# Gate products in two rounded parts, and a weight ring of 13 slots that grows later by 13

**Profile.** The page is one execution under the profiler, slowest core; times in us unless marked ns, Lnnn a source line. Parts: engine busy times, 40 slices in busy tenths (PEclk is TensorE's granted clock), DMA queues, the critical chain, the costliest instruction groups (busy, mean ns, idle before and its releaser), DMA issues.

```text
span 381.4 us, 5498 instructions; the slowest of 8 cores (376.4 to 381.4 us)
## 1 busy us (share of the span) xinstructions
PE 357.5 (94%) x2148; PEld 293.8 (77%) x2148; DVE 266.5 (70%) x471; ACT 177.8 (47%) x205; POOL 1.1 (0%) x13
## 2 busy tenths in 40 slices
PE   8999999999999999999999999798999999963992
PEld 8644544597879798888877989698998899962782
DVE  2587889889796989897979978515496310048893
ACT  4464318784838293838377971014311000052771
POOL 1000000000000000000000000000000000000000
PEclk9999999999999999999999999999999999996898
DMA  7999999998887398767419950999999999999701
GB/s 207 330 337 343 337 301 334 286 290 290 260 242 253 110 275 280 195 230 201 179 34 268 345 182 19 282 316 347 338 337 311 330 334 340 343 310 297 235 1 55
DMA packets 28280, 98.25 MB, mean 258 GB/s; under 512 B 3152, under 2 KB 4320, under 8 KB 28256
## 3 DMA queue, kind: packets, MB, share of 16 engines
q1 hardware_dynamic: 27936, 96.86, 79.1%
q10 hardware_dynamic: 320, 1.06, 1.0%
HBM read 97.37 MB, written 0.53 MB: 257 GB/s over the span
## 4 chain that ended last, share of the span: by engine, by line
PE 73%; DMA 15%; DVE 5%; ACT 5%; issue 1%; SPq 1%; ACTq 0%; DVEq 0%
PE psum L1148 20%; PE psum L1072 11%; PE psum L1126 7%; DMA ring<-in_out 7%; PE psum L1273 5%; DMA ring<-in_pg 5%; PE psum L1223 4%; PE psum L1111 4%; PE psum L1113 4%; PE psum L1112 4%; PE psum L1109 4%; PE psum L1264 3%; DMA h<-in_x 2%; PE psum L1306 2%; PE psum L1307 2%; PE psum L1308 2%
## 5 line engine op out<-in xcount | busy, mean ns | idle before, releaser
L1148 PEld LDWEIGHTS psum<-h_tail,ring 128*128 128x128 f32 x576 | 75.2, 189 | 6.1 <-issue 3.8
L1148 PE MATMUL psum<-h_tail,ring 128*128 128x143 f32 (+1 forms) x576 | 76.1, 285 | 0.0
L701 DVE SCALAR_TENSOR_TENSOR ring<-ring,c_row 128x1024 f32<-128x1024 f32 x45 | 53.4, 1220 | 6.4 <-DMA ring<-in_mod_first 3.9
L1072 PE MATMUL psum<-h,w_first 128*128 128x512 f32 x96 | 42.1, 594 | 0.5 <-ACT h L478 0.5
L1072 PEld LDWEIGHTS psum<-h,w_first 128*128 128x128 f32 x96 | 18.0, 190 | 22.4 <-issue 21.7
L764 DVE SCALAR_TENSOR_TENSOR bufs<-bufs,params 128x1024 f32<-128x1024 f32 x24 | 30.8, 1282 | 1.5 <-ACT bufs L532 1.0
L1111 PE MATMUL psum<-h_hi,w_hi 128*128 128x512 f32 x64 | 30.3, 474 | 0.7 <-ACT bufs L542 0.7
L1012 DVE TENSOR_TENSOR ring_lo<-ring,w_hi 128x1024 fp32r<-128x1024 f32 x11 | 12.9, 1220 | 25.7 <-ACT w_hi L629 25.7
L1126 PE MATMUL psum<-bufs,raw_g 128*128 128x512 f32 x64 | 29.7, 592 | 0.0
L1264 PE MATMUL psum<-H,ring 128*128 128x143 f32 (+3 forms) x208 | 25.3, 281 | 1.0 <-ACT H L609 0.7
L1264 PEld LDWEIGHTS psum<-H,ring 128*128 128x128 f32 x208 | 24.7, 189 | 1.6 <-issue 0.9
(11 more groups left out here) (165 smaller groups left out, 581.0 us busy)
## 6 DMA issues: line engine op xcount, KB each, us to landing
ring<-in_tok SPq DMA_DIRECT2D x36, 512.0 KB, 5.8
ring<-in_mod_late SPq DMA_DIRECT2D x29, 512.0 KB, 8.9
ring<-in_out SPq DMA_DIRECT2D x22, 512.0 KB, 18.8
ring<-in_mod_first SPq DMA_DIRECT2D x16, 512.0 KB, 18.0
ring<-in_pv SPq DMA_DIRECT2D x13, 512.0 KB, 18.8
ring<-in_pg SPq DMA_DIRECT2D x11, 512.0 KB, 19.6
more<-in_out SPq DMA_DIRECT2D x10, 512.0 KB, 15.5
h<-in_x SPq DMA_DIRECT2D x8, 512.0 KB, 16.0
```

Of the source, the lines that this page charges most:

```text
L701: nc.vector.scalar_tensor_tensor(out=slot(unit), in0=slot(unit), scalar=1.0, in1=c_row[:, :], op0=ALU.mult, op1=ALU.mult, accum_out=mods[: ...
L1072: ins_ = nc.tensor.matmul(psum[:, 2 * head + half, :], w_first[:, k, head * P:(head + 1) * P], h[:, k, cols], start=k == 0, stop=k == KB - 1)
L1148: ins_ = nc.tensor.matmul(psum[:, bank, 0:n], slot(unit)[:, k * P:(k + 1) * P], h_tail[:, k, ZN - n:], start=k == 0, stop=k == KB - 1)
```

**Timings so far.**

| what | value |
|---|---|
| time, median of 3 runs | 382.06 us (381.78 to 382.51) |
| the profiled execution: time, span of its slowest core | 383.68 us, 381.4 us |
| PE, DVE, ACT busy | 94%, 70%, 47% of the span |
| DMA | 98.25 MB, mean 258 GB/s |
| longest wait of the weight queue for a modulation of VectorE | 28.0 us |
| DMA from 228 to 232 us | 0 GB/s |
| TensorE idle before the last projection | 9.4 us |
| tanh of head 7 (ScalarE) starts | 222.14 us |

**Computes.**

```python
def rg_lru(x, w_a, b_a, w_x, b_x, lam):
    xh = x.reshape(bsz, s, LRU_HEADS, LRU_HEAD_DIM)
    r = jax.nn.sigmoid(jnp.einsum('bshi,hij->bshj', xh, w_a).reshape(bsz, s, width) + b_a)
    i = jax.nn.sigmoid(jnp.einsum('bshi,hij->bshj', xh, w_x).reshape(bsz, s, width) + b_x)
    log_a = -LRU_C * r * jax.nn.softplus(-lam)
    a, mult = jnp.exp(log_a), jnp.sqrt(-jnp.expm1(2.0 * log_a))
    u = mult * (i * x)
    # h_t = a_t * h_(t-1) + u_t, by associative scan
    return h

def even_mixer(h, ...):       # layer 0
    xa, ga, gb_post, gc_pre, v, gb = jnp.split(h @ w_in, EVEN_SPLITS, axis=-1)
    ya = rg_lru(causal_dwconv(xa, conv_w, conv_b), w_a, b_a, w_x, b_x, lam)
    yb = gb_post * causal_dwconv(gc_pre * v, sc_conv_w)
    return jnp.concatenate([ya * silu(ga), yb * silu(gb)], axis=-1) @ w_out

def odd_mixer(h, ...):        # layer 1
    v, g = jnp.split(h @ w_in, 2, axis=-1)
    # window means less v, per group: @ w_grp + b_grp, * scale * silu(g), @ w_out
```

**Change tried.** The gate weights and XC of heads 0 to 5 are split into a rounded part and a rest, and each gate product is three rounded matmuls. The ring starts with 13 slots; nine slots, and four that serve only up to unit pg 0, are added at unit out0 4. M and G have one buffer where they had two, and the rounded tiles of XC stand in the room of M_'s second half and of the old second G.

```diff
-RING = 14
-MORE = 5
+RING = 13
+MORE = 9
+EXTRA = 4
+ROUNDED = 6
...
-    FIRST_MORE = AT["tok", len(KINDS) * (HEADS - 1)]
+    FIRST_MORE = AT["out0", 4]
...
         if n == FIRST_MORE:
-            turns = [(RING + m, 0, None) for m in range(MORE)] + turns
+            turns = [(RING + m, 0, None) for m in range(MORE + EXTRA)] + turns
+        if n == AT["pg", 0]:
+            turns = [turn for turn in turns if turn[0] < RING + MORE]
...
-        XC, R, A, G = [buf(0), buf(1)], buf(2), A_[:, :], [gate_row[:, :], rstd_row[:, :]]
+        XC, R, A, G = [buf(0), buf(1)], buf(2), A_[:, :], gate_row[:, :]
         M = [M_[:, n, :] for n in range(2)]
-        H = M
+        xc_lo = M_rounded[:, 1, :]
...
+            def round_gates(i):
+
+                act.wait_ge(*gates_landed(i))
+                if i >= 2:
+                    act.wait_ge(i_full, i - 1)
+                nc.scalar.activation(g_hi[:, i % 2, :], raw_g[:, i % G_SLOTS, :], ACT.Copy).then_inc(g_hi_ready, 1)
...
+                if j < ROUNDED:
+                    act.wait_ge(tap_done, LEAD * (j + 1))
+                    if j:
+                        act.wait_ge(i_full, j)
+                    nc.scalar.activation(xc_hi[:, :], XC[j % 2], ACT.Copy).then_inc(xc_hi_ready, 1)
...
-                if j >= 2:
-                    act.wait_ge(ya_ready, j - 1)
-                elif j == 0:
+                if j:
+                    act.wait_ge(ya_ready, j)
+                else:
                     act.wait_ge(softplus_ready, 1)
-                nc.scalar.activation(M[j % 2], R, ACT.Tanh, scale=c8[:, 0, j:j + 1]).then_inc(th_ready, 1)
+                nc.scalar.activation(M[0], R, ACT.Tanh, scale=c8[:, 0, j:j + 1]).then_inc(th_ready, 1)
 
                 act.wait_ge(i_full, j + 1)
-                if j >= 2:
-                    act.wait_ge(scan_done, j - 1)
-                nc.scalar.activation(G[j % 2], banks(4), ACT.Sigmoid, bias=par("b_x", j)).then_inc(i_ready, 1)
+                if j:
+                    act.wait_ge(scan_done, j)
+                nc.scalar.activation(G, banks(4), ACT.Sigmoid, bias=par("b_x", j)).then_inc(i_ready, 1)
...
+            def conv_rest(i):
+
+                dve.wait_ge(xc_hi_ready, i + 1)
+                if i:
+                    dve.wait_ge(i_full, i)
+                nc.vector.tensor_tensor(xc_lo, XC[i % 2], xc_hi[:, :].bitcast(F32), ALU.subtract)\
+                  .then_inc(xc_lo_ready, 1)
...
                 short_conv(j)
+                if j < ROUNDED:
+                    conv_rest(j)
                 if j + 1 < HEADS:
                     edges(j + 1)
...
+                if j + 1 < ROUNDED:
+                    gate_rest(j + 1)
                 if j in ROUND_AT:
                     head_rest(ROUND_AT[j])
...
             def gate_product(which, i, full):
 
                 at = slice(which * P, (which + 1) * P)
-                pe.wait_ge(*gates_landed(i))
-                pe.wait_ge(tap_done, (CONV - 1) * (i + 1))
+                if i < ROUNDED:
+                    pe.wait_ge(g_lo_ready, i + 1)
+                    pe.wait_ge(xc_lo_ready, i + 1)
+                else:
+                    pe.wait_ge(*gates_landed(i))
+                    pe.wait_ge(tap_done, (CONV - 1) * (i + 1))
                 for half in range(2):
                     cols = slice(half * HALF, (half + 1) * HALF)
+                    if i < ROUNDED:
+                        bank = psum[:, 2 + 2 * which + half, :]
+                        nc.tensor.matmul(bank, g_hi[:, i % 2, at], xc_hi[:, cols], start=True, stop=False)
+                        nc.tensor.matmul(bank, g_lo[:, i % 2, at], xc_hi[:, cols], start=False, stop=False)
+                        ins_ = nc.tensor.matmul(bank, g_hi[:, i % 2, at], xc_lo[:, cols], start=False, stop=True)
+                        continue
```

More of the change, by code:

```diff
@@ L45 @@
 LAST_LATE = (len(MODS) - 1) * KB
-LATE_AT = {j: range(3 * j, 3 * (j + 1)) for j in range(HEADS)}
+LATE_COUNTS = (3, 3, 3, 3, 3, 3, 3, 3)
+LATE_AT = {j: range(sum(LATE_COUNTS[:j]), sum(LATE_COUNTS[:j + 1])) for j in range(HEADS)}
 ROUND_AT = {0: 2, 2: 3, 3: 4}
@@ L158, in build @@
         A_ = sb("A", [P, S])
+        with ExitStack() as rounded:
+            M_rounded = sb("M_rounded", [P, 2, S], F32R, rounded)
         M_ = sb("M", [P, 2, S])
+        with ExitStack() as rounded:
+            xc_hi = sb("xc_hi", [P, S], F32R, rounded)
         rstd_row = sb("rstd_row", [P, S])
@@ L166, in build @@
         raw_g = sb("raw_g", [P, G_SLOTS, 2 * P])
+        g_hi = sb("g_hi", [P, 2, 2 * P], F32R)
+        g_lo = sb("g_lo", [P, 2, 2 * P], F32R)
         GC = sb("GC", [P, ZN])
@@ L189, in build @@
             DIF = sb("DIF", [P, PB, OWN], F32, phase)
+            with ExitStack() as passing:
+                extra = sb("extra", [P, EXTRA, UNIT], F32, passing)
             Y1 = sb("Y1", [P, PB, OWN], F32, phase)
@@ L224, in build @@
         first_in = [sem(f"first_in{q}") for q in range(QUARTERS)]
-        slot_in = [sem(f"slot_in{n}") for n in range(RING + MORE)]
+        slot_in = [sem(f"slot_in{n}") for n in range(RING + MORE + EXTRA)]
         xr_in = [sem(f"xr_in{n}") for n in range(XR_SLOTS)]
@@ L276, in build @@
         i_full = sem("i_full")
+        g_hi_ready = sem("g_hi_ready")
+        g_lo_ready = sem("g_lo_ready")
+        xc_hi_ready = sem("xc_hi_ready")
+        xc_lo_ready = sem("xc_lo_ready")
         r_ready = sem("r_ready")
@@ L343, in slot @@
             where = SLOT_OF[AT[unit]]
-            return ring[:, where, :] if where < RING else more[:, where - RING, :]
+            if where < RING:
+                return ring[:, where, :]
+            return more[:, where - RING, :] if where < RING + MORE else extra[:, where - RING - MORE, :]
         def landed(unit):
@@ L388, in gate_load @@
                 if i >= G_SLOTS:
-                    sp.wait_ge(i_full, i - G_SLOTS + 1)
+                    sp.wait_ge(g_lo_ready, i - G_SLOTS + 1)
                 sp.dma_start(raw_g[:, i % G_SLOTS, :], ins["gates"][i]).then_inc(gate_in[i % G_SLOTS], 16)
@@ L555, in _ @@
                 round_h(k)
+            round_gates(0)
             for j in range(HEADS):
@@ L564, in _ @@
                 nc.scalar.activation(SIGA[:, :], psum[:, TBANK["ga", j], 0:TN], ACT.Sigmoid).then_inc(siga_ready, 1)
+                if j + 1 < ROUNDED:
+                    round_gates(j + 1)
                 if j in ROUND_AT:
@@ L598, in _ @@
                 act.wait_ge(th_ready, j + 1)
-                nc.scalar.activation(M[j % 2], M[j % 2], ACT.Sqrt, bias=cst[:, 1:2]).then_inc(m_ready, 1)
+                nc.scalar.activation(M[0], M[0], ACT.Sqrt, bias=cst[:, 1:2]).then_inc(m_ready, 1)
             for m in range(KB):
@@ L773, in restart @@
                 starts_a = A.rearrange("p (b n) -> p b n", n=P)[:, :, 0]
-                starts_m = M[i % 2].rearrange("p (b n) -> p b n", n=P)[:, :, 0]
+                starts_m = M[0].rearrange("p (b n) -> p b n", n=P)[:, :, 0]
                 step(nc.vector.tensor_tensor(starts_m, starts_m, mask("keep", CORES), ALU.mult))
@@ L777, in restart, with gate_rest @@
                 step(nc.vector.tensor_tensor(starts_a, starts_a, mask("keep", CORES), ALU.mult))
+            def gate_rest(i):
+                dve.wait_ge(g_hi_ready, i + 1)
+                if i >= 2:
+                    dve.wait_ge(i_full, i - 1)
+                nc.vector.tensor_tensor(g_lo[:, i % 2, :], raw_g[:, i % G_SLOTS, :], g_hi[:, i % 2, :].bitcast(F32),
+                                        ALU.subtract).then_inc(g_lo_ready, 1)
+            def conv_rest(i):
[4 more added lines that the diff above has]
+                  .then_inc(xc_lo_ready, 1)
             def gated_input(i):
@@ L782, in gated_input @@
                 dve.wait_ge(tap_done, (CONV - 1) * (i + 1))
-                nc.vector.tensor_tensor(G[i % 2], G[i % 2], XC[i % 2], ALU.mult).then_inc(gx_ready, 1)
+                nc.vector.tensor_tensor(G, G, XC[i % 2], ALU.mult).then_inc(gx_ready, 1)
             def rooted(i):
@@ L788, in rooted @@
                 dve.wait_ge(gx_ready, i + 1)
-                nc.vector.tensor_tensor(G[i % 2], G[i % 2], M[i % 2], ALU.mult).then_inc(gm_ready, 1)
+                nc.vector.tensor_tensor(G, G, M[0], ALU.mult).then_inc(gm_ready, 1)
             def recur(i):
-                u = G[i % 2]
+                u = G
                 dve.wait_ge(gm_ready, i + 1)
@@ L797, in recur @@
                 dve.wait_ge(u_ready, i + 1)
-                nc.vector.tensor_tensor_scan(H[i % 2], A, u, 0.0, ALU.mult, ALU.add).then_inc(scan_done, 1)
+                nc.vector.tensor_tensor_scan(M[0], A, u, 0.0, ALU.mult, ALU.add).then_inc(scan_done, 1)
                 dve.wait_ge(scan_done, i + 1)
                 dve.wait_ge(ga_done, i + 1)
-                nc.vector.tensor_tensor(y0[:, i, :], H[i % 2][:, T0:], SGA[:, i % 2, :], ALU.mult).then_inc(ya_ready, 1)
+                nc.vector.tensor_tensor(y0[:, i, :], M[0][:, T0:], SGA[:, i % 2, :], ALU.mult).then_inc(ya_ready, 1)
```

(1 more changed line is left out.)

**After the run.** Run time went up by 4.4%.

The change made the kernel slower: 399.14 us (median of 4 runs, 398.06 to 399.84) against 382.28 us (381.78 to 383.03), a ratio of 1.0437 with a 95% interval of 1.0406 to 1.0468, or +16.9 us. In the profiled executions the slowest core's span went from 381.4 to 396.7 us.

What follows compares the result with a forecast made beforehand. It took TensorE as the bound until 224 us, then weight transfers until the last projection starts. Heads net 4.9 + 2.3 + 0.4 - 3.9 = +3.7 us; 382.1 + 9.3 + 3.7 = 395.1, set at 394.5 us, range 389.5 to 399.

Steps and rivals of the forecast that it cites:

- The direction: Whole kernel: chances given were slower 0.94, within 0.2% 0.02, faster 0.04.
- Which units stand behind the release: Weight ring: out0 unit 1 takes late modulation 18's slot, where before it was unit 7; six units more stand behind it.
- that the queue is idle until then: Weight queue: it stops until late modulation 18 releases its slot, and new slots bring nothing while it is stopped.
- Six units at 1.54 us, 9.3 us: Weight queue behind the release: six more units of 0.52 MB, 1.54 us each at 340 GB/s, add 9.3 us.
- the chain from there to the last projection is transfers: From the release on the queue is full; the chain is transfers, then rounding, then TensorE at 349.4 us.
- TensorE's own path: TensorE up to the last projection: moves by 11.5 us plus a slow restart, with 9.4 us of waiting to absorb it.
- both delays reach the end: End of kernel: the 9.3 us of added units and the 3.7 us later release both count in full; a little may hide.
- Single M and G buffers in heads 6 and 7, 4.9 us: Heads 6 and 7: tanh must wait for the previous head's product, so the last recurrence ends 4.9 us later.
- The saving of 0.33 us for each gate product: Heads 0 to 5: six rounded matmuls take 1.39 us against 1.72 us in float32; twelve products save 3.9 us.
- Head 0, a loss of 2.3 us: XC's rest, a 1.2 us VectorE pass behind the short convolution, starts the first gate product at about 90.0, not 87.7 us.
- the sum of 13.0 us: Whole kernel: 9.3 us for six units plus 3.7 us for the later release, 382.1 to 395.1 us.
- The faster case of the prediction: If the release did not stop the queue early, slots would fill the idle stretch, the 9.4 us wait go: about 373 us.

**Why the prediction was nearly right, and where it fell short.**

The main cause of the measured +16.9 us (399.14 against 382.28 us) is the reach of the ring. A ring of 13 slots that grows only at unit 4 of the layer 0 output product gives unit 1 of that product the slot of late modulation 18, and VectorE does this modulation only after the last recurrence; six more units than before then stand behind that one release. TensorE waited 17.4 us for a transfer at that place, where it had waited 2.7 us. With this ring alone put into the kernel before, the time rose by 10.4 us (ratio 1.027). With the same slots added 12 units earlier in the order, at the first token unit of head 7, the wait was gone and the cores at full clock took 375.4 us instead of 394.9. The heads of the change with a ring that reaches as far as the old one cost the rest, 5.6 us on the four cores that kept the clock.

The direction and the main mechanism were as forecast; 394.5 us was predicted with a range of 389.5 to 399, and the median of 399.14 us lies at its upper edge. The increase was +12.4 us predicted (+13.0 us as summed up) and +16.9 us measured. Step by step, with the release being the end of late modulation 18, and with numbers of the slowest core of each kernel where no mean is named:

- Which units stand behind the release, and that the queue is idle until then: right. The queue issued the first unit of the layer 0 output product at 208.4 us and three more only from the release on.
- Six units at 1.54 us, 9.3 us: right in size. The start of the last projection moved 8.0 us more than the release in the change (9.6 us in the mean of the eight cores), and 10.7 us with the ring alone (11.2 us less the 0.5 us by which its release was later).
- That the chain from there to the last projection is transfers: shown in part. From the release to the last weights the transfers were busy 98% of the time at 323 GB/s (before: 98%, 324 GB/s), but the chain of waits runs through TensorE from 247.85 to 332.84 us, as the queue in its turn waits for slots that TensorE releases. The two limits lie close together here, and no run parts them.
- TensorE's own path, said to move by 11.5 us and a slow restart: too small. The first product of layer 1 started 21.3 us later (285.8 against 264.5 us). TensorE still had 5.3 us of waiting ahead of the last projection where it had 9.4 us.
- That both delays reach the end: right for the larger one, and only in part shown for the other. With two buffers for heads 6 and 7 the release came 4.8 us earlier, and the time fell by 3.1 us, or by 4.7 us measured against the kernel before beside each. With the rounding of head 0's gate weights moved ahead, the release came 2.3 us earlier, and the time fell by 0.8 us, or 2.4 us so measured, with intervals that touch.
- Single M and G buffers in heads 6 and 7, 4.9 us: the mechanism is right, and so is the size. The two terms named for it, 2.9 and 2.4 us, add up to 5.3 us, so part of the agreement is luck. Head 6's copy of gc came 2.4 us later than before (202.5 against 200.1 us) and the release 7.2 us later, so the two heads lost 4.8 us. Tanh waited 2.9 and 3.6 us.
- The saving of 0.33 us for each gate product: right, where nothing else waits. SIGB of head 0 was 5.65 us late (100.16 against 94.51 us) and head 6 began 2.4 us late, so heads 1 to 5 gave back 3.3 us: ten products of 0.33 us. The 0.4 us that were allowed there for VectorE did not appear. With two buffers for heads 6 and 7 the way from SIGB of head 0 to the release was 138.8 us in the mean of the cores, 3.3 us less than in the kernel before, so single buffers in heads 0 to 5 cost nothing.
- Head 0, a loss of 2.3 us less the saving of 0.7 us, so +1.6 us: the step that was mis-sized. It lost 5.65 us on the slowest core and 4.8 us in the mean. The wait for the rest of XC was 2.2 us there, but ahead of it VectorE stood 3.4 us for the first rounding of the gate weights, which ScalarE had behind the convolution and two roundings of h, and TensorE stood 2.4 us for it. With this rounding moved ahead that wait was gone and the release 2.3 us earlier. And after the second wait the granted clock was 0.51 for 3.4 us, which cost 1.8 us. 2.4 + 2.2 + 1.8 - 0.7 is 5.7 us. On five of the eight cores the clock fell after the first wait instead, the second wait was 0.6 to 0.7 us, and the loss 1.6 us smaller.

So the release came 7.2 us later (6.4 us in the mean) and not 3.7 us. In the mean of the cores the last projection started 16.0 us later, 3.0 us more than the sum of 13.0 us; 2.7 us of this arose ahead of the release and 0.3 us behind it. The remaining 0.9 us to the +16.9 us lies within what the kernel before differs from set to set (1.5 us). The prediction looked at VectorE's place for the new passes and not at ScalarE's queue, which feeds them, and it gave the clock nothing in head 0, where a fall cost 1.8 us.

What sets that clock is known here only in part. The granted clock was 0.51 after the 2.2 us wait of head 0, and 0.50 until 254 us after the 17.4 us wait, both the lower level of 1.2 GHz. But a wait of 2.2 to 2.5 us was not always followed by a fall: in the version with the rounding moved ahead, all eight cores had it and four stayed at 1.00. The Trainium skill (TensorE: Matmul & The Clock Gate, "What's actually happening") has the idle state at 1.2 GHz, and activity releases it. The trace agrees for the long wait, and for the short one on some cores only. Whether the slow matmuls behind the 17.4 us wait cost the kernel time is open: the chain of waits runs through them, while the transfers were the other limit close by.

The faster case of the prediction, with the growth early enough to fill the idle stretch, was given as about 373 us. The version with that growth ran its full-clock cores in 375.4 us of span, which is about 377 us of time by the 2 us that lie between span and time here; the wait ahead of the last projection, which was to go, was still 5.6 us. As a whole that version took 394.1 us in its best execution, for the clock of its other cores.

**What to carry to other kernels.**

In a ring with one queue in order, ask of each added slot at which unit it enters and which unit is the first that needs a slot held by slow work; the number of slots counts only if they enter ahead of that unit. When a buffer pair is made single, look at the part of the loop with the least other work between two rounds: here heads 0 to 5 hid it and heads 6 and 7 paid 4.8 us. And look for the place of a small new pass in the orders of both engines, the one that does it and the one that waits for it: a 0.4 us rounding at a late place in ScalarE's order held VectorE for 3.4 us and TensorE for 2.4 us.

**What the runs showed of the hardware.**

The granted clock has a third value here. In the version whose ring grows at head 7's first unit, cores 0, 1, 4 and 5 fell from 1.00 to 0.81 near 226 us and stayed there up to 380 us, while cores 2, 3, 6 and 7 kept 1.00; a group of 16 matmul records of 128x143 took 2.35 us instead of 1.96. In its next execution it was cores 2, 3, 6 and 7 that were slow. The Trainium skill (TensorE: Matmul & The Clock Gate, "Seeing it yourself") tells of a peak-current limiter that takes a die to 13/16 of the clock, 81.2%. The level agrees with the 0.81; that the whole die goes together does not, for cores 0 and 1 were at a mean of 0.91 while cores 2 and 3 of the same die were at 0.98. It differs between kernels and between chips: on one chip the early growth had it in all four executions, the ring alone in three of six, and the kernel before in none of seven; on another chip the kernel before had it in all seven, in pairs of cores at 401 to 406 us of span beside 374 to 382 us for the others. No run here tells what sets it off, so it is not shown that taking a wait out of a kernel brings it on.
